# Differential attention: one key tile in four of the long heads multiplied from parts, and the third and fourth value products exchanged

## The edit

In every turn that works on a quarter of a long head's keys, the third of its four tiles is multiplied from parts. ScalarE writes `aT_hi`, a rounded copy of the transposed tile, ahead of the plain copy; GpSimd subtracts it from `aT` in place (`aT_lo` has the memory of `aT`), and TensorE makes the product of three fp32r matmuls. The values of those tiles are split once for a head, by ScalarE (`v_hi`) and VectorE (`v_lo`, in the memory of `v`). The fourth tile's product is issued ahead of the third's, and GpSimd's subtraction stands ahead of its work on the far half in a turn.

```diff
+        QUARTERS, PARTED = TMAX // KC, 2
...
+        v_lo = m.beneath("v_lo", [P, 2, TMAX // P, P], FP32R)
         v = m.sb("v", [P, 2, TMAX // P, P])
...
+        aT_lo = m.beneath("aT_lo", [P, 2, G * P], FP32R)
         aT = m.sb("aT", [P, 2, G * P])
...
+        v_hi = m.sb("v_hi", [P, 2, QUARTERS, P], FP32R)
+        aT_hi = m.sb("aT_hi", [P, G * P], FP32R)
...
+        def in_parts(t, c):
+            o = old_of(t)
+            return c == PARTED and o is not None and o.units == QUARTERS
+
+        part_units = [old_of(t).k0 + PARTED for t in range(TURNS + LAG) if in_parts(t, PARTED)]
...
+        def splits_at(t):
+            for head in range(len(heads)):
+                if units[first_group[head]] == QUARTERS and t == G * first_group[head] + QUARTERS - 1:
+                    return head
+            return None
...
         def pool_turn(pool, t):
...
+            if in_parts(t, PARTED):
+                unit = old_of(t).k0 + PARTED
+                pool.wait_ge(aT_ready, unit + 1)
+                pool.tensor_tensor(aT_lo[:, unit % 2], aT[:, unit % 2], aT_hi[:, :], ALU.subtract).then_inc(aT_low, 1)
             if 1 <= t <= TURNS:
                 far(Turn(t - 1))
...
             def transposes(o, c):
...
                 if unit >= 2:
                     pe.wait_ge(aT_ready, unit - 1)
+                if unit - 2 in part_units:
+                    pe.wait_ge(aT_low, parts_until(unit - 2))
...
             def values(o, c):
...
                 pe.wait_ge(aT_ready, unit + 1)
-                pe.matmul(oT_ps[:, :], v[:, o.head % 2, kt], aT[:, unit % 2], start=kt == 0, stop=kt == o.nk - 1).then_inc(values_done, 1)
+                if unit in part_units:
+                    pe.wait_ge(v_low, LONG.index(o.head) + 1)
+                    pe.wait_ge(aT_low, parts_until(unit))
+                    product3(pe, oT_ps[:, :], v_hi[:, o.head % 2, o.quarter], v_lo[:, o.head % 2, kt], aT_hi[:, :], aT_lo[:, unit % 2], False, o.quarter == QUARTERS - 1).then_inc(values_done, 1)
+                    return
+                pe.matmul(oT_ps[:, :], v[:, o.head % 2, kt], aT[:, unit % 2], start=kt == 0, stop=o.nk == QUARTERS and kt == o.nk - 1).then_inc(values_done, 1)
...
             for c in range(max(ku, nu - 2)):
-                if c < ku:
+                if c < ku and not in_parts(t, c):
                     values(o, c)
+                if c == PARTED + 1 and in_parts(t, PARTED):
+                    values(o, PARTED)
                 if c + 2 < ku:
                     transposes(o, c + 2)
...
         def evacuate(act, t, c):
             unit = old_of(t).k0 + c
             act.wait_ge(turned, unit + 1)
             if unit >= 2:
-                act.wait_ge(values_done, unit - 1)
+                act.wait_ge(values_done, unit if unit - 2 in part_units else unit - 1)
+            if unit in part_units:
+                act.activation(aT_hi[:, :], t_ps[:, unit % 2], ACT.Copy)
             act.activation(aT[:, unit % 2], t_ps[:, unit % 2], ACT.Copy).then_inc(aT_ready, 1)
...
         def act_turn(act, t):
...
+            if splits_at(t) is not None:
+                head = splits_at(t)
+                act.wait_ge(v_in[head % 2], (head // 2 + 1) * 16)
+                act.activation(v_hi[:, head % 2], in_quarters(v, head), ACT.Copy).then_inc(v_high, 1)
...
         def dve_turn(dve, t):
...
+            if splits_at(t) is not None:
+                head = splits_at(t)
+                dve.wait_ge(v_high, LONG.index(head) + 1)
+                dve.tensor_tensor(in_quarters(v_lo, head), in_quarters(v, head), v_hi[:, head % 2], ALU.subtract).then_inc(v_low, 1)
```

More of the change, by code:

```diff
@@ L58, in sb, with beneath @@
         return self.ctx.enter_context(self.nc.sbuf_tensor(f"{self.phase}_{name}", shape, dtype, side=side))
+    def beneath(self, name, shape, dtype=FP32, side="left"):
+        with self.nc.sbuf_tensor(f"{self.phase}_{name}", shape, dtype, side=side) as under_the_next_one:
+            return under_the_next_one
     def ps(self, name, shape):
@@ L1564, in phase_diff @@
         aT_ready = m.sem("aT_ready")
+        aT_low = m.sem("aT_low")
+        v_high, v_low = m.sem("v_high"), m.sem("v_low")
         values_done = m.sem("values_done")
@@ L1613, in phase_diff, with parts_until, in_quarters @@
         OWN = LAST - 3
+        def in_parts(t, c):
+            o = old_of(t)
+            return c == PARTED and o is not None and o.units == QUARTERS
+        part_units = [old_of(t).k0 + PARTED for t in range(TURNS + LAG) if in_parts(t, PARTED)]
+        def parts_until(unit):
+            return sum(u <= unit for u in part_units)
+        def splits_at(t):
[3 more added lines that the diff above has]
+            return None
+        LONG = [head for head, (_, T, _) in enumerate(heads) if T == TMAX]
+        def in_quarters(buffer, head):
+            return buffer[:, head % 2].rearrange("p (q c) v -> p q c v", c=QUARTERS)[:, :, PARTED]
         def store(sp, g):
@@ L2247, in _ @@
             diff.pool_turn(pool, CLOSE)
+            diff.pool_turn(pool, CLOSE + 1)
             for n in range(N):
```

## The program it belongs to

```python
def block(inp):
    qblk, t0 = inp
    tq = t0.astype(jnp.float32) + jnp.arange(Q_BLOCK, dtype=jnp.float32)
    bias = -slopes[:, None, None] * jnp.abs(tq[:, None] - pos[None, :])
    s = jnp.einsum('ibhqd,ibhkd->ibhqk', qblk, kh) + bias
    p = jax.nn.softmax(s, axis=-1)
    a = p[0] - lam * p[1]
    return jnp.einsum('bhqk,bhkv->bhqv', a, vh)
```

## The kernel as it stood

| what | value |
|---|---|
| median time | 3306.93 us |
| the profiled execution's own time | 3305.3 us |
| its span | 3303.5 us |
| TensorE busy | 3235.2 us (98%) |
| VectorE busy | 2013.7 us (61%) |
| ScalarE busy | 1329.1 us (40%) |
| GpSimd busy | 1083.1 us (33%) |
| value products (L1767), first to last start | 1993.1 to 2650.3 us |

### Its profile

One profiled execution on the slowest core, in us unless ns is written; L12 is line 12 of the kernel. 1 busy time (PEld: TensorE's weight loads), 2 busy tenths in 40 slices (PEclk: granted clock), 3 DMA queues, 4 the chain that ended last, 5 costly groups with the idle time before them and its releaser, 6 DMA issues. The chain is left out here.

```text
span 3303.5 us, 50996 instructions
## 1 busy us (share of the span) xinstructions
PE 3235.2 (98%) x19052; PEld 2542.8 (77%) x19052; DVE 2013.7 (61%) x4622; ACT 1329.1 (40%) x2170; POOL 1083.1 (33%) x491
## 2 busy tenths in 40 slices
PE   8999999999999999999999997999999999999998
PEld 6888888887888888888877775666666667888887
DVE  3322312225676667666758788888888668556654
ACT  3111111114344334433423336677777665223421
POOL 3322313243333333333333334555555442000000
PEclk9999999999999999999999999999999999999999
DMA  6545445466454444544448985121221368667561
GB/s 227 188 160 190 156 155 188 159 199 221 132 196 145 160 165 143 199 141 134 139 151 281 332 259 158 61 77 39 83 77 39 115 210 300 227 209 249 175 217 70
DMA packets 319014, 555.63 MB, mean 168 GB/s; under 512 B 35694, under 2 KB 115438, under 8 KB 318768
## 3 DMA queue, kind: packets, MB, share of 16 engines
q1 hardware_dynamic: 267296, 471.66, 43.6%
q10 hardware_dynamic: 51472, 80.71, 6.6%
HBM read 382.43 MB, written 169.82 MB: 167 GB/s over the span
## 5 line engine op out<-in xcount | busy, mean ns | idle before, releaser
L794 POOL TENSOR_TENSOR glaf_w_lo<-early_raw,glaf_w_hi 128x1024 fp32r<-128x1024 f32 x140 | 345.0, 2465 | 612.0 <-ACT glaf_w_hi L768 610.4
L823 PE MATMUL glaf_dense_acc<-h_hi,glaf_w_hi 128*128 128x512 f32 x1120 | 449.7, 401 | 1.4 <-POOL glaf_w_lo L794 0.9
L823 PE MATMUL glaf_dense_acc<-h_lo,glaf_w_hi 128*128 128x512 f32 x1120 | 438.2, 391 | 0.0
L823 PE MATMUL glaf_dense_acc<-h_hi,glaf_w_lo 128*128 128x512 f32 x1120 | 436.1, 390 | 0.0
L1890 DVE CUSTOM_DVE_ANT_0 front_p<-diff_s_ps,ahead_table 128x512 f32<-128x512 f32 x544 | 346.8, 686 | 57.6 <-PE diff_s_ps L1743 55.3
L566 POOL TENSOR_TENSOR proj_w_lo<-early_raw,proj_w_hi 128x1024 fp32r<-128x1024 f32 x84 | 202.8, 2414 | 477.3 <-DVE proj_w_hi L516 477.3
L1827 ACT ACTIVATE front_p<-front_p,diff_neg_max 128x2048 f32<-128x2048 f32 (+1 forms) x160 | 278.6, 1742 | 7.4 <-DVE diff_neg_max L1898 7.3
L1767 PE MATMUL diff_oT_ps<-diff_aT,diff_v 128*128 128x512 f32 x544 | 273.0, 603 | 6.9 <-ACT diff_aT L1820 6.9
L226 PE MATMUL proj_acc<-h_hi,proj_w_hi 128*128 128x512 f32 x672 | 263.3, 392 | 0.6 <-POOL proj_w_lo L566 0.6
L228 PE MATMUL proj_acc<-h_hi,proj_w_lo 128*128 128x512 f32 x672 | 262.0, 390 | 0.0
L227 PE MATMUL proj_acc<-h_lo,proj_w_hi 128*128 128x512 f32 x672 | 261.8, 390 | 0.0
(11 more groups left out here) (221 smaller groups left out, 7117.3 us busy)
## 6 DMA issues: line engine op xcount, KB each, us to landing
early_raw<-in_w_zg SPq DMA_DIRECT2D x180, 512.0 KB, 4.1
early_raw<-in_w_stream SPq DMA_DIRECT2D x80, 512.0 KB, 3.6
scratch_zg<-glaf_dense_out SPq DMA_DIRECT2D x140, 256.0 KB, 2.2
items_raw<-in_w_br SPq DMA_DIRECT2D x120, 256.0 KB, 2.8
merge_gate<-scratch_zg SPq DMA_DIRECT2D x120, 256.0 KB, 3.4
scratch_featT<-proj_out ACTq DMA_DIRECT2D x80, 256.0 KB, 2.3
items_br_hi<-scratch_item_hi SPq DMA_DIRECT2D x60, 256.0 KB, 5.6
items_br_lo<-scratch_item_lo SPq DMA_DIRECT2D x60, 256.0 KB, 6.6
```

The costliest lines, as they stand in the source:

```text
L794: pool.tensor_tensor(self.w_lo[:, s], self.raw[:, u % self.RAW], self.w_hi[:, s], ALU.subtract).then_inc(self.lo_split, 1)
L823: done = pe.matmul(self.acc[:, u % self.banks], a, x, start=i == 0, stop=i == self.PER - 1)
```

## Timing with the edit

Slower: a run takes 0.59% more time than it did.

The changed kernel takes 3326.32 us (median; 3324.53 to 3329.77) where the kernel before took 3306.91 us beside it. The ratio is 1.0059, with a 95% interval of 1.0047 to 1.0072: slower by 19.4 us. The prediction was 3316 us (3303 to 3327).

What follows compares the result with a forecast made beforehand. The prediction took TensorE to bound the long heads' turns. A saving of 10 us, a first-turn stall of 14 us and third- and fourth-turn delays of 5 us summed to +9 us: 3316 us, likely 3303 to 3327 us.

Steps and rivals of the forecast that it cites:

- The sign: Whole kernel: slower, by 9 us; chance of slower by over 0.2% 0.60, within 0.2% 0.27, faster by over 0.2% 0.13.
- the main mechanism: Long heads' turns: the fourth tile's product, now first, waits for its evacuation behind two ScalarE copies of the third.
- What bounds the phase: Long heads' turns: TensorE is the bound, busy 400.0 us of the stretch from 2200 to 2600 us.
- The saving, 0.15 us a turn from 0.86 us for a fp32 product against 0.70 us for three matmuls on parts: The 64 turns with a parted tile: the cheaper third-tile product saves 10 us in all, if nothing waits.
- The wait in a group's first turn, 0.96 us from two places of 0.48 us: First turns of 15 of the 16 groups: TensorE stalls for the later ScalarE evacuation, 14 us in all.
- No wait in the second turn, 0.15 us in the third and fourth: Second turn: evacuation waits for its transposes anyway, no stall; third and fourth: about 0.15 us late, 32 times, 5 us.
- GpSimd's subtraction is covered by the fourth tile's copy and product: Parted turns: the 1.27 us subtraction starts 0.5 us before the fourth copy ends and fits under it and the 0.86 us product.
- The value splits cost nothing, as ScalarE idles where they fall: Long heads: the four value splits fall where ScalarE idles; no cost in the sum.
- The last group has no exponentials, so no wait: Last of the 16 groups: its turns have no exponentials, so the 0.96 us first-turn stall is left out there.
- The sum: Whole kernel: saving of 10 us against stalls of 14 and 5 us, +9 us, so 3316 us.

## Looking back

### Why the kernel became slower by 19 us where 9 us were forecast

The main cause of the measured outcome is a wait of TensorE for ScalarE: the exchange and the additional copy move what the first product at a turn's end needs by two places back in ScalarE's queue. The exchange alone made the kernel 12.8 us slower (3319.27 against 3306.47 us), and leaving only the additional copy out of the changed kernel gave 9.1 us back (3317.23 against 3326.32 us). Of the 19.0 us by which this phase grew, 14 lie in the turns that also compute scores, and 5 in the last five turns, where the forecast had almost none. The sign and the main mechanism were as forecast. The forecast of 9 us was less than half of the measured 19 us, and the 3326.32 us lie in the stated range (up to 3327) by 0.7 us only.

- **What bounds the phase.** The prediction took TensorE for the bound and every idle moment on it for lost time. That held: TensorE was busy for 2.1 us more in a span 21.8 us longer.
- **The saving, 0.15 us a turn from 0.86 us for a fp32 product against 0.70 us for three matmuls on parts.** Right, within 0.02 us. A group's second turn, which has no wait, shrank from 9.32 to 9.19 us, and where TensorE had stood before the two products, they took 1.82 us with both in fp32 and 1.66 us with one from parts and GpSimd's subtraction left out. The Trainium skill ("FP8 and Floating Point Precision", section "TensorE Precision Notes") says that true fp32 takes four passes through the array; the trace is near that, 0.86 us being 3.7 times 0.235 us.
- **The wait in a group's first turn, 0.96 us from two places of 0.48 us.** Right. The turn grew by 0.88 us, and without GpSimd's subtraction by 0.81 us, which is 0.96 less 0.15. With the exchange alone it grew by 0.49 us, without the additional copy it lost 0.48 us again, and with the two exponentials ahead of it 0.43 us shorter each it was back at 8.07 us (8.04 before). So the queue is what delays it. The Trainium skill ("PSUM — Partial Sum Buffer", section "Engine vs sequencer instructions") says that ScalarE's queue is strictly first in, first out, and the trace agrees: the fourth tile's copy starts 0.48 us after the third's, at 2306.85 us, though its transposes were done at 2305.76 us.
- **No wait in the second turn, 0.15 us in the third and fourth.** Right. The second shrank by the saving; the third, which would have shrunk as well, stayed at 8.86 us (8.87 before) with the subtraction left out, and the fourth took 10.81 us in most groups, against 10.78.
- **GpSimd's subtraction is covered by the fourth tile's copy and product.** This step failed, by a small amount in many turns. Its 1.27 us were right, but the cover, 0.48 us of the copy and 0.86 us of the product, had 1.34 us, and the matmuls on parts start 0.15 us behind the subtraction's end (2308.32 and 2308.47 us). So they came 0.07 us late in a group's first and third turn, and in three fourth turns, where GpSimd had another subtraction directly ahead of it, 0.3 us late. Without the subtraction a middle group takes 37.75 us, against 37.93, and the whole kernel 4.2 us less. With the parts but without the exchange the kernel took 3376.44 us, so what the exchange covers is worth 50 us.
- **The value splits cost nothing, as ScalarE idles where they fall.** ScalarE did, but half of each split is VectorE's. Its 0.69 us just ahead of the first long group delayed the scores, and TensorE waited 1.77 us there, against 1.17 us before: 0.6 us, once.
- **The last group has no exponentials, so no wait.** This is the step that cost most. The prediction took the exponentials to be the only thing that makes the fourth evacuation late. But in the last five turns there are no scores either, and scores are what TensorE does between a tile's transposes and its product elsewhere. Before, the third tile's product lay there (0.86 us); with the exchange the fourth's product comes right behind its own transposes and waits for its evacuation. One such turn of the changed kernel, all engines:

```profile
2652.24 0.60 PE L1794 MATMUL diff_t_ps<-all_ident,diff_a 128*128 128x128 f32 x4
...
2652.87 0.60 ACT L1867 ACTIVATE diff_aT<-diff_t_ps 128x512 f32<-128x512 f32 x1 [0.21 <-PE diff_t_ps L1794]
...
2653.52 0.30 PEld L1810 LDWEIGHTS diff_oT_ps<-diff_aT,diff_v 128*128 128x128 f32 x2 [0.93 <-ACT diff_aT L1867]
2653.53 1.12 PE L1810 MATMUL diff_oT_ps<-diff_aT,diff_v 128*128 128x512 f32 x2 [0.69 <-ACT diff_aT L1867]
```

  TensorE is idle for 0.69 us, in each of four turns 0.7 to 0.8 us. The first of the five grew most, from 8.77 to 10.77 us: it still has exponentials in ScalarE's queue, and GpSimd's subtraction took 1.95 us there and made TensorE stand for another 0.50 us. The last two groups grew by 6.1 us; with the exchange alone by 4.5 us; and with these five turns put back as they were by 0.7 us, which made the kernel 5.0 us faster than the changed one.
- **The sum.** The forecast was -10 + 14 + 5 = +9 us, or 0.96 + 0.30 - 0.60 = 0.66 us a group with exponentials. The 13 middle groups took 0.88 us more each: 3 us in all above the forecast, which is nearly what leaving GpSimd's subtraction out gave back there (2.4 us). The first long group took 1.4 us more, 0.6 of it for VectorE's split. The last two took 6.1 us more, where the forecast has 0.4. Together that is 19 us.

### What to carry to other kernels

Before an order of two products is exchanged, look at what the first of them now needs and how many instructions stand ahead of that on the engine that makes it; each of them shifts TensorE by its own distance (0.48 us here) wherever the old order had no slack. Look apart at the turns at the end of a pipeline: work that covers a round trip in the steady state (the scores here) is missing there, and a small number of turns (5 of 64) took more than a quarter of the loss. A cheaper product (0.13 to 0.16 us of 0.86) is worth less here than one copy of the same tile (0.48 us) on the engine in front of it, where TensorE waits for that engine. And a work of 1.27 us is not covered by 1.34 us of other work: what comes behind it started 0.15 us after its end.

### What the runs showed of the hardware

TensorE's granted clock fell for a few microseconds behind a wait. The windows of the changed kernel around the slow subtraction (us, then the busy time of PE, PEld, DVE, ACT, POOL, then the granted clock, DMA share, GB/s):

```profile
2636.00:2639.40 3.40, 1.13 (x2) 0.30 (x3) 2.92 (x4) 1.74 (x5) 3.14 (x3) 1.00 0.65 199
2639.40:2643.60 4.20, 4.18 (x20) 3.79 (x21) 0.00 (x0) 2.27 (x4) 3.33 (x2) 0.59 0.98 335
```

TensorE was busy for 1.13 of 3.40 us, and in the 4.20 us behind that the mean granted clock was 0.59, that is mostly the lower of its two levels (1.2 GHz, not 2.4); the chain of waits has matmuls 0.43 us apart there, not 0.235. By the row's mean this would cost 0.41 x 4.20 = 1.7 us, an estimate, and one that is too high: leaving the subtraction out took 1.7 us from the last two groups in all, the wait of 0.50 us included, and the granted clock was 1.00 in both of these windows then.

GpSimd's subtraction of 128x512 took 1.26 to 1.30 us in 63 of its 64 runs, and 1.95 us in the one that started at 2637.33 us, while VectorE worked on an operation with two operands in SBUF (2636.82 us, 1.33 us long). The other 63 did not start beside such an operation. The Trainium skill ("SBUF — State Buffer", section "SBUF: two separate sides") says that the two engines share a port pair that one of them holds for a whole instruction. The rows agree with that: the subtraction ended 1.12 us after VectorE's operation. It did so too in the same turn of three other kernels, where it took 2.25 us (additional copy left out), 1.89 us (no exchange) and 2.25 us (shorter exponentials). In the kernel with shorter exponentials 15 more subtractions started while VectorE was at another operation with two operands in SBUF, and all ended 1.14 to 1.15 us after it: 12 took 1.70 to 1.74 us, and three, which started only 0.13 to 0.15 us before VectorE's end, 1.28 to 1.29 us. So the subtraction's end followed VectorE's each time. No run here changes VectorE's operation alone.
